# A hybrid decoder layer: residual stores issued by ScalarE, the output bias added by accumulating DMA, a fifth staging buffer, and VectorE's block work reordered

**Profiler page.** The page is one execution under the profiler, slowest core; times in us unless marked ns, Lnnn a source line. Parts: engine busy times, 40 slices in busy tenths (PEclk is TensorE's granted clock), DMA queues, the critical chain, the costliest instruction groups (busy, mean ns, idle before and its releaser), DMA issues.

```text
span 1283.1 us, 18869 instructions; the slowest of 8 cores (1276.5 to 1283.1 us)
## 1 busy us (share of the span) xinstructions
PE 1185.2 (92%) x6396; PEld 612.6 (48%) x6396; DVE 646.6 (50%) x848; ACT 403.8 (31%) x687; POOL 186.3 (15%) x210
## 2 busy tenths in 40 slices
PE   2898999999989999998998989999985899999997
PEld 1343444444455666444564434444432456666443
DVE  3132221231299898766225899998555522222232
ACT  4386311224412211255544313211344421111111
POOL 0200001241161000001010470000023300000000
PEclk9898999999999999999999999999997999999998
DMA  8799743369624344237937826342255796444121
GB/s 234 122 202 200 146 77 60 134 134 198 115 50 83 67 70 79 83 109 139 193 55 188 206 50 115 69 83 65 99 131 148 178 192 128 66 76 74 66 98 65
DMA packets 41626, 149.11 MB, mean 116 GB/s; under 512 B 5120, under 2 KB 5760, under 8 KB 41504
## 3 DMA queue, kind: packets, MB, share of 16 engines
q0 software_dynamic: 22736, 81.96, 38.6%
q1 hardware_dynamic: 18512, 65.80, 15.7%
q10 hardware_dynamic: 288, 0.14, 0.0%
HBM read 203.40 MB, written 27.65 MB: 180 GB/s over the span
## 4 chain that ended last, share of the span: by engine, by line
PE 77%; DVE 7%; DMA 6%; issue 5%; ACT 4%; POOL 0%; DVEq 0%; SPq 0%; ACTq 0%; POOLq 0%
PE psg L457 25%; PE psu L462 25%; PE psd L495 21%; DMA sb_stg<-xp 4%; PE psd L542 3%; PE psd L517 2%; ACT sb_xn L688 2%; DVE sb_xb L915 1%; DMA xr<-sb_stg 1%; DVE sb_stg L888 1%; DVE sb_xa L915 1%; DVE sb_xb L918 1%; PE pst L554 1%; DMA sb_stg<-xr 1%; DVE sb_sg L953 1%
## 5 line engine op out<-in xcount | busy, mean ns | idle before, releaser
L495 PE MATMUL psd<-sb_w,sb_h 128*128 128x512 bf16 (+1 forms) x1496 | 328.1, 380 | 4.3 <-DVE sb_stg L888 4.3
L862 DVE TENSOR_TENSOR sb_h<-psu,sb_sg 128x368 bf16<-128x368 f32 (+1 forms) x220 | 131.7, 599 | 272.3 <-PE psu L462 258.3
L655 ACT ACTIVATE sb_sg<-psg 128x368 f32<-128x368 f32 (+1 forms) x220 | 115.6, 525 | 430.3 <-PE psg L457 413.9
L495 PEld LDWEIGHTS psd<-sb_w,sb_h 128*128 128x128 bf16 (+1 forms) x1496 | 148.0, 99 | 177.6 <-issue 7.8
L462 PE MATMUL psu<-sb_xb,sb_w 128*128 128x368 bf16 x1200 | 212.4, 320 | 7.1 <-DVE sb_h L862 7.1
L457 PE MATMUL psg<-sb_xb,sb_w 128*128 128x368 bf16 x1200 | 212.3, 320 | 5.0 <-ACT sb_sg L664 4.6
L457 PE MATMUL psg<-sb_xa,sb_w 128*128 128x512 bf16 x800 | 194.1, 386 | 17.1 <-ACT sb_xa L696 11.1
L462 PE MATMUL psu<-sb_xa,sb_w 128*128 128x512 bf16 x800 | 192.4, 384 | 4.2 <-DVE sb_h L862 4.2
L688 ACT ACTIVATE sb_xn<-sb_stg 128x1024 bf16<-128x1024 f32 (+1 forms) x68 | 71.7, 1054 | 312.0 <-DVE sb_stg L888 281.4
L462 PEld LDWEIGHTS psu<-sb_xb,sb_w 128*128 128x128 bf16 x1200 | 117.4, 98 | 78.9 <-issue 10.5
L457 PEld LDWEIGHTS psg<-sb_xb,sb_w 128*128 128x128 bf16 x1200 | 117.2, 98 | 75.4 <-issue 6.0
(11 more groups left out here) (90 smaller groups left out, 619.2 us busy)
## 6 DMA issues: line engine op xcount, KB each, us to landing
sb_w<-wgu POOLq DMA_DIRECT2D x88, 512.0 KB, 11.6
sb_w<-wd POOLq DMA_DIRECT2D x44, 512.0 KB, 5.1
xr<-sb_stg SPq DMA_DIRECT2D x32, 512.0 KB, 5.1
sb_stg<-xr SPq DMA_DIRECT2D x32, 512.0 KB, 4.3
sb_stg<-xp SPq DMA_DIRECT2D x30, 512.0 KB, 9.0
yp<-sb_stg SPq DMA_DIRECT2D x15, 512.0 KB, 2.6
sb_w<-win POOLq DMA_DIRECT2D x12, 512.0 KB, 14.4
sb_w<-wout POOLq DMA_DIRECT2D x8, 512.0 KB, 17.5
```

The costliest lines, as they stand in the source:

```text
L495: ins = e.matmul(psd[DNO[x] % 2][0:rows, :], lhsT=h[:, j, c0:c0 + rows], rhs=flat_w(n0, flat), start=(j == 0), stop=(j == JC - 1))
L655: e.activation(out=dst[:, 0:N], in_=psg[UNIT_NO[u] % 2][:, 0:N], func=AF.Silu).then_inc(a_g.s, 1)
L862: e.tensor_tensor(out=h[:, j, c0:c0 + N], in0=psu[UNIT_NO[u] % 2][:, 0:N], in1=sg_t[k][:, 0:N], op=ALU.mult).then_inc(v_un.s, 1)
```

**Old kernel.**

| what | value |
|---|---|
| measured time, median of 3 | 1283.68 us (1282.8 to 1287.3) |
| profiled execution: time, span | 1284.65 us, 1283.1 us |
| spans of the 8 cores | 1276.5 to 1283.1 us |
| TensorE matmul busy | 1185.2 us, 92% |
| VectorE busy | 646.6 us, 50% |
| ScalarE busy | 403.8 us, 31% |
| GpSimd busy | 186.3 us, 15% |
| chain that ended last | TensorE 77%, VectorE 7%, DMA 6%, issue 5%, ScalarE 4% |
| granted TensorE clock, mean | 0.977 |
| store `xr` from staging | 32 issues on SyncE, 5.1 us to landing |
| load staging from `xr` | 32 issues on SyncE, 4.3 us to landing |
| GpSimd bias addition | 17, mean 2486 ns, 42.3 us in all |

**Task.**

```python
x = x + 0.5 * swiglu(rmsnorm(x, g1), w1g, w1u, w1d)          # D_FF = 2816
z = rmsnorm(x, gm) @ w_in + b_in                             # 1536 columns
u = z[..., :512] * sigmoid(z[..., 512:1024])
c = silu(layernorm(depthwise_causal_conv(u, w_dw) + b_dw))   # width 31
q = multiscale_pool(z[..., 1024:]) # trailing means of 2/4/8/16 minus token, linear, scale
x = x + concat([c, q], -1) @ w_out + b_out
x = x + 0.5 * swiglu(rmsnorm(x, g2), w2g, w2u, w2d)
y = rmsnorm(x, g_final)
```

**Modification.** ScalarE issues the stores of the residual rows, just before it reads them for the deviation, and the final stores of group 0; SyncE keeps the loads and the final stores of group 1. The bias is added in DRAM by an accumulating DMA of GpSimd's queue, after the `d1` store of a block, for both groups; the `out` load waits for it. There are 5 staging buffers, and the bias's own buffer is gone. In the output projection VectorE normalises a block after the first residual half of the next; in the down stages the convolution or LayerNorm work comes before `normalise` or `finish`. The small state outputs are stored before the last result rows.

```diff
-NSTG = 4
+NSTG = 5
+NBO = 4
...
+        def store(e, v):
+
+            for k, (kind, r0, p0, nr) in enumerate(out_pieces(v)):
+                dst = {"p": yp, "s": ys, "r": xr}[kind]
+                e.dma_start(out=dst[r0:r0 + nr, :], in_=stage(v)[p0:p0 + nr, :]).then_inc(d_st[VNO[v] % NSTG].s, 16)
...
             # ScalarE, deviation(v)
                 else:
                     e.wait_ge(v_x.s, v_x.at((v, 1)))
+                    if v[0] != "d2":
+                        store(e, v)
...
+            def store_y(b):
+                e.wait_ge(v_y.s, v_y.at(("d2", b)))
+                store(e, ("d2", b))
+
             def down_phase(f, G):
                 for i, b in enumerate(BLOCKS[G]):
+                    if (f, G) == (1, 0) and i:
+                        store_y(b - 1)
                     deviation((f"d{f + 1}", b))
...
             for i, b in enumerate(BLOCKS[1]):
+                if i == 0:
+                    store_y(BLOCKS[0][-1])
                 deviation(("out", b))
...
             # VectorE, residual(v, i, x, scale)
                     e.wait_ge(*x_landed(v))
-                    if v[0] == "out" and v in g_b.value:
-                        e.wait_ge(g_b.s, g_b.at(v))
...
             # VectorE, down_phase(f, G)
                     residual(v, i, ("d", f, b, i), 0.5)
+
+                    if (f, G) == (0, 1):
+                        beside_first(n)
+                    if (f, G) == (1, 0):
+                        beside_second(n)
                     if i == 1 and f == 0:
                         normalise(v)
                     if i == 1 and f == 1:
                         finish(v)
-                    if (f, G) == (0, 1):
-                        beside_first(n)
-                    if (f, G) == (1, 0):
-                        beside_second(n)
+
+            def out_phase(G):
+                for i, b in enumerate(BLOCKS[G]):
+                    v = ("out", b)
+                    residual(v, 0, ("o", b, 0), 1.0)
+                    if i:
+                        normalise(("out", b - 1))
+                    residual(v, 1, ("o", b, 1), 1.0)
+                    if G == 1 and i == 0:
+                        ln_scale(1, 2)
+                    elif G == 1 and i == 1:
+                        ln_shift(1, 2)
+                normalise(v)
...
             # GpSimd
             def add_bias(b):
+
                 rows = rows_of(b)
-                if group_of(b) == 0:
-                    v = ("d1", b)
-                    e.wait_ge(v_xn.s, v_xn.at(v))
-                else:
-                    v = ("out", b)
-                    e.wait_ge(*x_landed(v))
-                x = stage(v)[0:rows, :]
-                e.tensor_tensor(out=x, in0=x, in1=bob[0:rows, :], op=ALU.add).then_inc(g_b.s, 1)
+                bo = d_bo[b % NBO]
+                e.wait_ge(*stored(("d1", b)))
+                if b >= NBO:
+                    e.wait_ge(bo.s, bo.at(b - NBO))
+                e.dma_start(out=xr[b * 128:b * 128 + rows, :], in_=gains["bout"][0:rows, :], accum_op=ALU.add, max_dma_last_dim=4096).then_inc(bo.s, 16)
...
             cast_load(JC - 4)
             cast_load(DSL)
+            for b in BLOCKS[1][:-2]:
+                add_bias(b)
             cast_load(6)
+            for b in BLOCKS[1][-2:]:
+                add_bias(b)
...
-            cast_load(3)
-            for i, b in enumerate(BLOCKS[1]):
-                add_bias(b)
-                if i % 2 or i > 5:
-                    cast_load()
             cast_load(len(WEIGHTS))
...
             # SyncE, load(n)
-                if v[0] in ("out", "d2"):
-
-                    e.wait_ge(*stored(("d1" if v[0] == "out" else "out", v[1])))
+                if v[0] == "out":
+
+                    bo = d_bo[v[1] % NBO]
+                    e.wait_ge(bo.s, bo.at(v[1]))
+                elif v[0] == "d2":
+                    e.wait_ge(*stored(("out", v[1])))
...
+            last = list(BLOCKS[1])
+            for n in range(1, len(VISITS)):
+                v = VISITS[n]
+                if n >= NSTG and VISITS[n - NSTG] == ("d2", last[0]):
+                    store_last(last.pop(0))
+                load(n)
...
             e.dma_start(out=nps_new[:, :], in_=psnew[:, :, :].rearrange("p c n -> p (c n)")).then_inc(d_new.s, 16)
+            for b in last:
+                store_last(b)
```

More of the change, by code:

```diff
@@ L250, in build_program @@
         gb2 = sb("gb2", (128, D))
-        bob = sb("bob", (128, D))
         ubuf = sb("u", (128, 4, CH + HMAX), BF16)
@@ L329, in build_program @@
         d_gb2 = sig("d_gb2", ["gm", "gf"], 16)
-        d_bout = sig("d_bout", ["bout"], 16)
+        d_bo = [sig(f"d_bo{i}", range(i, NB, NBO), 16) for i in range(NBO)]
         d_w = [sig(f"d_w{i}", [n for n in range(len(WEIGHTS)) if n % NW == i], 16) for i in range(NW)]
@@ L388, in build_program @@
         v_ln = sig("v_ln", [(G, t, i) for G, t in ln_tiles for i in range(5)])
-        g_b = sig("g_b", [("d1", b) for b in BLOCKS[0]] + [("out", b) for b in BLOCKS[1]])
         g_hist = sig("g_hist", range(2))
@@ L1070, in _ @@
             e.wait_ge(d_gb1.s, d_gb1.at("g2"))
-            for b in BLOCKS[0]:
-                v = ("out", b)
-                residual(v, 0, ("o", b, 0), 1.0)
-                residual(v, 1, ("o", b, 1), 1.0)
-                normalise(v)
+            out_phase(0)
             for i, (j, t) in enumerate(gu_order(1, 0)):
@@ L1083, in _ @@
             down_phase(1, 0)
-            for i, b in enumerate(BLOCKS[1]):
[L1085 to L1092, removed]
+            out_phase(1)
             for j, t in gu_order(1, 1):
@@ L1166, in _ @@
             cast_load(JC)
-            e.wait_ge(d_bout.s, d_bout.total())
             for b in BLOCKS[0][:-2]:
@@ L1202, in load @@
             def load(n):
-                if n >= len(VISITS):
-                    return
                 v = VISITS[n]
@@ L1211, in load, with store_last @@
                         e.wait_ge(v_xn.s, v_xn.at(was))
-                if v[0] in ("out", "d2"):
-                    e.wait_ge(*stored(("d1" if v[0] == "out" else "out", v[1])))
+                if v[0] == "out":
[3 more added lines that the diff above has]
+                    e.wait_ge(*stored(("out", v[1])))
                 for k, (kind, r0, p0, nr) in enumerate(pieces(v)):
                     src = {"meta": meta, "p": xp, "s": xs, "r": xr}[kind]
[L1217 to L1231, removed]
+                    e.dma_start(out=stage(v)[p0:p0 + nr, :], in_=src[r0:r0 + nr, :]).then_inc(d_x[n % NSTG].s, 16)
+            def store_last(b):
+                e.wait_ge(v_y.s, v_y.at(("d2", b)))
+                store(e, ("d2", b))
             load(0)
             e.dma_start(out=gb1[:, :], in_=gains["g1"][:, :]).then_inc(d_gb1.s, 16)
[L1235 to L1239, removed]
+            last = list(BLOCKS[1])
[4 more added lines that the diff above has]
+                load(n)
+                if v == ("n1", 13):
                     e.dma_start(out=gb2[:, :], in_=gains["gm"][:, :]).then_inc(d_gb2.s, 16)
-                    e.dma_start(out=bob[:, :], in_=gains["bout"][:, :]).then_inc(d_bout.s, 16)
                     e.dma_start(out=invc[:, :], in_=invc_d[:, :]).then_inc(d_invc.s, 16)
@@ L1245, in _ @@
                     e.dma_start(out=nps_old[:, :], in_=spool[:, DSEQ * CC:PH * CC]).then_inc(d_old.s, 16)
-                if v == ("d1", 1):
+                if v == ("d1", 4):
                     e.wait_ge(v_xn.s, v_xn.at(("n1", NB - 1)))
                     e.dma_start(out=gb1[:, :], in_=gains["g2"][:, :]).then_inc(d_gb1.s, 16)
-                if v == ("out", 4):
+                if v == ("d2", 0):
                     e.wait_ge(v_xn.s, v_xn.at(("d1", NB - 1)))
                     e.dma_start(out=gb2[:, :], in_=gains["gf"][:, :]).then_inc(d_gb2.s, 16)
-                store(n)
-                load(n + NSTG)
             e.wait_ge(v_un.s, v_un.at(("z", 1, 3, 2)))
```

**Outcome.** The edit saved 1.2% of the run time.

| what | before | after |
|---|---|---|
| median | 1283.91 us | 1271.03 us |
| ratio after/before, 95% interval | | 0.9879 (0.9869 to 0.9888), that is 15.5 us less |
| `xr` store to landing (page) | 5.1 us | 9.3 us |
| `xr` reload to landing (page) | 4.3 us | 11.0 us |
| gate/up weight load to landing (page) | 11.6 us | 21.2 us |

Nine of the 20 executions of the changed kernel ran slower, with a lower clock on some of the cores: the median includes them, the ratio leaves them out, and the profiled one (1285.92 us) is among them. Core 3 is read here, which was not one of those cores and is also the core that the page before shows; its span went from 1283.1 to 1262.6 us. The latencies of the page in the table are those of its slowest core, core 5; on core 3 they are 9.7, 11.3 and 19.7 us.

What follows compares the result with a forecast made beforehand. TensorE, busy for 92% of the span, was taken to bound the kernel, so only its waits could be won. Terms 6 + 16 + 4 + 3 + 2 = 31 us, less 3, gave 28 us: 1256 us, range 1243 to 1272.

Steps and rivals of the forecast that it cites:

- the sum: Forecast gains of 6 (first output projection), 16 (second), 4 (down stages), 3 (start) and 2 us (end): 31 us, less 3.
- VectorE's new order: Output projections: normalising block n behind the first residual of block n+1 hides about 1.78 us of VectorE idling per block.
- The down stage of FFN 2, group 0: Down stages: side work before the finish removes most of a 3.27 us wait and its slow matmuls, about 4 us.
- the first output projection: First output-projection stage: it loses little to waits for VectorE, about 6 us with its start and end, to be won.
- the way to 1300 us: 17 accumulating transfers in GpSimd's queue hold next weights or reloads back by 2 to 3 us each: about 1300 us.
- store issues on ScalarE: 3 us taken off the gain, for these and for ScalarE waiting for finished rows before the next deviation.
- The second output projection: Second output-projection stage: bias already in DRAM, a fifth buffer and the new order win back 16 us.
- The ends: Start: fifth buffer loads block 5 one block earlier, 3 us; end: four small stores no longer come last, about 2 us.

**Why the prediction was right in direction and half short in size.**

The forecast was 1256 us, 28 us less than before, in a range of 1243 to 1272 us. The median was 1271.03 us, just inside the range; by the ratio the gain was 15.5 us, a little over half of the forecast. That the time fell inside the range is luck in part: on core 3 a loss of 7.7 us that the sum did not hold met a gain of 7.7 us that it did not hold either.

**The main cause of the gain is VectorE's new order.** The forecast said that VectorE sat between two residuals waiting for ScalarE's deviation, and that putting a block's normalise after the first residual of the next would hide that. With this order alone on the old kernel the time was 0.9899 of before, about 13 us less; with the old order put back into the changed kernel it was 1281.15 us, 0.9974 of before. The down stage of FFN 2, group 0, was put at 4 us and won 7.2 (87.7 to 80.5 us on core 3, and 87.6 again with the old order). The rest of the change is not idle: with the bias transfers moved to a better place the kernel took 0.9768 of before, about 17 us less than the order alone. As the change was made, the place of these transfers cost 14 us and so hid most of that.

**The step that failed is the first output projection.** The forecast gave it 6 us of gain; it became 7.7 us longer (36.5 to 44.2 us on core 3). The sum had no term for the reload of a block, which took 4.3 us to landing before. In the changed kernel it took 11.0 us over the span and 15.7 us around this stage, and VectorE stood 8.35 us for one of them, with TensorE 6.70 us behind it. What held the reloads up, for the most part, are the accumulating DMAs that add the bias to group 1's blocks. They stood in GpSimd's queue ahead of the next gate/up weights, and they and the late weights filled the DMA engines while the output projection stored and reloaded its blocks: GpSimd's queue took 71.8% of the engines' time around this stage, 34.5% before. Without the bias the stage took 34.2 us and the kernel 1254.68 us; with the same nine transfers issued some 170 us later (from 766 instead of 593 us), one after each weight load, 34.3 us and 1254.92 us. So the amount of work cost nothing that shows, and its place cost about 14 us.

That 1254.92 us lies so near to the forecast's 1256 us is luck in part. With the transfers moved, core 3 won 2.2 us in the first output projection, 9.9 in the second, 7.2 in the down stage, 0.5 at the start and 1.5 at the end, where the sum had 6, 16, 4, 3 and 2; and it won 8.9 us in the first gate/up stage, for which the sum had no term.

**The forecast named this danger and left it out of its sum.** It gave the slow transfers, holding weights or reloads back, as the way to 1300 us, and took off 3 us for something else, store issues on ScalarE. In the first output projection those cost nothing that shows: with the stores still on ScalarE and the bias out of the way, the loss was gone. What they cost elsewhere no run shows by itself. Nor was it GpSimd's waiting for an earlier addition, up to 33.96 us at a time: with a semaphore for each transfer the weights were issued on time, and the kernel still took 1267.6 us. Queue and engines were shared, whoever issued. This agrees with the Trainium skill, page "DMA: Bandwidth & Descriptors", section "Issuing engines are not separate DMA queues", which says that transfers started by ScalarE, SyncE or GpSimd end up on the same 16 DMA engines and interleave: here the reloads were issued by SyncE and the additions by GpSimd, and around the first output projection a reload landed after 15.7 us, against 7.3 us once the additions were moved.

**The second output projection** was to win 16 us and won 11.5 (65.3 to 53.8 us on core 3). The forecast's reason was partly wrong: it counted GpSimd's bias addition ahead of each residual among the losses. With that addition left in place and the new order alone the stage took 51.1 us on core 3 (48.6 to 59.4 us over the cores), and VectorE waited for GpSimd only 6.3 us in the whole span. So the order alone can win as much as the whole change did. It is not the only thing that wins there: with the old order put back into the changed kernel the stage took 60.8 us, still 4.5 us below before. What kept it from winning more are, at least in part, late reloads: in the changed kernel VectorE waits 16.8 us for them in this stage, and as long in the kernel without any bias, against 4.9 us in the whole span with the order alone. Whether the stores on ScalarE's queue or the earlier loads into the fifth buffer make them late stays open.

**The ends** were about right. A fifth buffer was to start the first gate/up matmul 3 us earlier. On core 3 it started at 27.1 instead of 28.0 us, and at 30.9 us with four buffers; over the eight cores it started at 28.0 to 31.4 us before, at 26.2 to 28.2 us after, and at 27.8 to 31.0 us with four buffers. The end was to win 2 us: from TensorE's last matmul to the end of the span it went from 9.4 us (1283.1 - 1273.7) to 7.9 us (1262.6 - 1254.7).

**Not forecast:** the first gate/up stage, 177.2 to 169.5 us on core 3. Before, ScalarE stood 9.60 us there for a prompt block, and TensorE 6.08 us behind it (timeline of core 3 of the kernel before):

```profile
118.31 1.06 ACT L688 ACTIVATE sb_xn<-sb_stg 128x1024 bf16<-128x1024 f32 x1 [9.60 <-DMA sb_stg<-xp]
...
123.18 3.35 PE L457 MATMUL psg<-sb_xa,sb_w 128*128 128x512 bf16 x8 [6.08 <-ACT sb_sg L655]
```

The fifth buffer is not the reason, since the stage took 167.7 us with four; nor is VectorE's order, since it took 169.4 us with the old one. The load of the bias rows that shared that queue is gone in the changed kernel; that this is the reason was not tried.

**What to carry to other kernels.**

Before work is moved off an engine onto DMA, look at what stands behind it in the same queue and what the DMA engines do in the stage after: here the same transfers cost 14 us in front of the next stage's weights and nothing that shows when they were issued later, one after each weight load, where the profile showed idle slices. A latency read from a trace (4.3 us for a reload) holds only as long as the queues stay as empty as they were. And where one engine alternates between freeing a bank and a step that waits for a third engine, moving that step behind the next bank's release can be worth a per cent (here 0.9899) with nothing else changed.

**What the runs showed of the hardware that was not expected.**

An accumulating transfer from DRAM to DRAM keeps the DMA engines busy for longer than a weight load of the same 512 KB. The DMA view of core 3 from 740 to 880 us, with the same 18 weight loads in both, first without any bias and then with the nine additions there (busy tenths; GpSimd's queue with packets, MB and the share of 16 engines' time that its packets took; down weights with their time to landing):

```profile
DMA  3000399994808080705271707180708080800044
...
q0 software_dynamic: 2663, 9.66, 41.5%
...
sb_w<-wd POOLq DMA_DIRECT2D x11, 512.0 KB, 6.1
```

```profile
DMA  3000399999999999999999999999969580800045
...
q0 software_dynamic: 3920, 14.22, 73.2%
...
sb_w<-wd POOLq DMA_DIRECT2D x11, 512.0 KB, 15.8
```

Nine blocks of at most 512 KB took the queue's share from 41.5% to 73.2% of 140 us, 44.4 us of all 16 engines; over 8 full blocks and one of 80 rows that is an estimate of 5.1 us each. The 18 weight loads alone took 58.1 us, an estimate of 3.2 us each. The down weights landed after 15.8 us instead of 6.1, and TensorE lost nothing that shows: gate/up took 163.6 us and down 80.5 us in both kernels. Issuing an addition took GpSimd about 0.85 us, against 0.53 us for a weight load.
